# Cross attention of an encoder layer: the row norm as the exponential's factor, row sums a block later, output projection with 416 moving columns

## The diff under test

The queries are no longer scaled: ScalarE rounds them straight from PSUM and VectorE takes the low part from there. The row's factor enters as the `scale` of the exponential, and VectorE multiplies the negated maxima by it in two small operations a head. For the first norm the diagonal and its spread are gone. The last row sums of that norm come after `xq(0)`, those of the next norm one block later. `o_hi` and `o_lo` become one tile `o_pair`, `xo` uses `paired`, and so `x2` is added up by two VectorE operations instead of one.

```diff
...
@@ -748,6 +747,8 @@
                 pool.wait_ge(row_mean, 2 * n + 2)
+                if n == 1:
+                    pool.wait_ge(x_exp, 2 * X_HEADS)
                 for q, (q0, r) in enumerate(QT):
...
@@ -995,17 +996,15 @@
                         sums += 1
-            for m in range(sums, KT - 1):
-                row_sums(m, 0, WIN, sq2)
 
             def xq(m, parts=range(KT)):
                 b = XQ0 + m
                 if parts[0] == 0:
                     blocks_split(pe, b)
                     if m >= 6:
-                        pe.wait_ge(q_scaled, m - 1)
+                        pe.wait_ge(q_split, m - 1)
                     elif m >= 4:
-                        pe.wait_ge(q_scaled, m - 3)
+                        pe.wait_ge(q_split, m - 3)
                     elif m < 2:
@@ -1018,8 +1017,8 @@
                 pe.wait_ge(q_split, 2 * h + 2)
-                if h < 2:
-                    pe.wait_ge(q_scaled, h + 3)
+                if h == 0:
+                    pe.wait_ge(q_split, 3)
                 if h >= 2:
...
@@ -1053,26 +1050,22 @@
                     if m == 0:
-                        pe.wait_ge(q_scaled, KT)
+                        pe.wait_ge(q_split, KT)
                     elif m in (2, 3):
                         pe.wait_ge(x_exp, 2 * m + 2)
                     elif m >= 4:
                         pe.wait_ge(x2_done, m - 3)
                 pe.wait_ge(o_split, k0 + count)
-                w = [z[:, b % RING, :, :] for z in (blk_hi, blk_lo)]
-                ins = three(late_banks[m % 4][:, 0:WIN], [((w[0][:, k, :], w[1][:, k, :]), (o_hi[:, k, :], o_lo[:, k, :])) for k in range(k0, k0 + count)],
-                            first=k0 == 0, last=k0 + count == KT)
+                ins = paired(b, late_banks[m % 4], o_pair, WIN, k0, count, k0, first=k0 == 0, last=k0 + count == KT)
                 if k0 + count == KT:
                     ins.then_inc(xo_done, 1)
 
 
             xq(0)
-            xq(1, range(KT // 2))
-            row_sums(KT - 1, 0, WIN, sq2)
-            xq(1, range(KT // 2, KT))
-            xq(2, range(KT // 2))
-            spread_rows(0)
-            xq(2, range(KT // 2, KT))
+            for m in range(sums, KT):
+                row_sums(m, 0, WIN, sq2)
+            xq(1)
+            xq(2)
             xq(3)
@@ -1098,12 +1091,11 @@
                 xo(m, 6, 2)
-            row_sums(0, 1, WIN, sq2)
             for m in range(3, KT):
                 xo(m, 0, KT // 2)
-                row_sums(m - 2, 1, WIN, sq2)
+                row_sums(m - 3, 1, WIN, sq2)
                 xo(m, KT // 2, KT // 2)
-            row_sums(KT - 2, 1, WIN, sq2)
+            row_sums(KT - 3, 1, WIN, sq2)
 
@@ -1119,6 +1111,7 @@
                 if n == 0:
+                    row_sums(KT - 2, 1, WIN, sq2)
                     row_sums(KT - 1, 1, WIN, sq2)
@@ -1318,13 +1311,9 @@
 
-            def spread_out():
-                act.wait_ge(row_spread, 1)
-                nc.scalar.copy(row_scale[:, :], ps_t[0][:, 0:WIN]).then_inc(row_ready, 1)
-
             def q_high(m):
-                act.wait_ge(q_scaled, m + 1)
-                nc.scalar.mul(q_hi[:, m, :], raw[:, m % 2, :], X_SCALE).then_inc(q_hi_done, 1)
+                act.wait_ge(xq_done, m + 1)
+                nc.scalar.mul(q_hi[:, m, :], xq_bank(m)[:, 0:WIN], X_SCALE).then_inc(q_hi_done, 1)
                 if m:
@@ -1335,7 +1324,7 @@
                     nc.scalar.activation(x_prob[0:r, h % 2, q, :], x_banks[h % 2][0:r, q * N_MEM:(q + 1) * N_MEM], ACT.Exp,
-                                         bias=neg_max[0:r, c:c + 1], accum_out=row_sum[0:r, c:c + 1]).then_inc(x_exp, 1)
+                                         bias=neg_max[0:r, c:c + 1], scale=sub_rstd[0:r, q:q + 1], accum_out=row_sum[0:r, c:c + 1]).then_inc(x_exp, 1)
 
...
@@ -1625,6 +1613,8 @@
                     nc.vector.tensor_scalar(sub_ms[0:r, q:q + 1], bank[0:r, 0:1], 1.0 / D, EPS, ALU.mult, ALU.add).then_inc(row_mean, 1)
+                if n == 0:
+                    return
                 dve.wait_ge(row_rstd, 2 * n + 2)
@@ -1649,21 +1639,24 @@
             def q_low(m):
-                dve.wait_ge(xq_done, m + 1)
-                if m == 0:
-                    dve.wait_ge(row_ready, 1)
-                if m >= 2:
-                    dve.wait_ge(q_split, m - 1)
-                nc.vector.tensor_tensor(raw[:, m % 2, :], xq_bank(m)[:, 0:WIN], row_scale[:, :], ALU.mult).then_inc(q_scaled, 1)
                 dve.wait_ge(q_hi_done, m + 1)
-                nc.vector.scalar_tensor_tensor(q_lo[:, m, :], raw[:, m % 2, :], X_SCALE, f32(q_hi[:, m, :]), ALU.mult, ALU.subtract).then_inc(q_split, 1)
+                nc.vector.scalar_tensor_tensor(q_lo[:, m, :], xq_bank(m)[:, 0:WIN], X_SCALE, f32(q_hi[:, m, :]), ALU.mult, ALU.subtract).then_inc(q_split, 1)
 
             def cross_max(h):
+                nonlocal steps
                 dve.wait_ge(x_score, h + 1)
                 for q, (_, r) in enumerate(QT):
                     c = 2 * h + q
                     nc.vector.tensor_reduce(neg_max[0:r, c:c + 1], x_banks[h % 2][0:r, q * N_MEM:(q + 1) * N_MEM], AX.X, ALU.max,
-                                            negate=True).then_inc(x_max, 1)
+                                            negate=True).then_inc(dve_step, 1)
+                steps += 2
+                dve.wait_ge(dve_step, steps)
+                if h == 0:
+                    dve.wait_ge(row_rstd, 2)
+                for q, (_, r) in enumerate(QT):
+                    c = 2 * h + q
+                    nc.vector.tensor_scalar(neg_max[0:r, c:c + 1], neg_max[0:r, c:c + 1], sub_rstd[0:r, q:q + 1], None, ALU.mult).then_inc(x_max, 1)
 
...
@@ -1708,17 +1701,17 @@
                 dve.wait_ge(xo_done, m + 1)
-                nc.vector.tensor_tensor(x2[:, m, :], late_banks[m % 4][:, 0:WIN], x1[:, m, :], ALU.add).then_inc(x2_done, 1)
+                add_up(x2[:, m, :], late_banks[m % 4], WIN, x1[:, m, :], x2_done)
                 if m < KT - 1:
                     block_lo(XO0 + m + 4)
                 dve.wait_ge(h2_hi, m + 1)
                 nc.vector.scalar_tensor_tensor(h_lo[:, m, :], x2[:, m, :], gain(G_FFN, m), f32(h_hi[:, m, :]), ALU.mult, ALU.subtract).then_inc(h2_split, 1)
             row_scales(1)
             dve.wait_ge(late_in, 32)
-            dve.wait_ge(row_spread, 2)
+            dve.wait_ge(row_spread, 1)
 
             nc.vector.tensor_tensor(row_scale[:, :], ps_t[0][:, 0:WIN], mask[:, :], ALU.mult).then_inc(row_ready, 1)
-            dve.wait_ge(row_ready, 2)
+            dve.wait_ge(row_ready, 1)
 
...
```

More of the change, by code:

```diff
@@ L358, in build @@
         q_hi, q_lo = at("q_hi", [P, KT, WIN], F32R, 143), at("q_lo", [P, KT, WIN], F32R, 149.5)
-        o_hi, o_lo = at("o_hi", [P, KT, WIN], F32R, 156), at("o_lo", [P, KT, WIN], F32R, 162.5)
+        o_pair = at("o_pair", [P, KT, 2, WIN], F32R, 156)
         x2 = at("x2", [P, KT, WIN], F32, 169)
         x_prob = at("x_prob", [P, 2, 2, N_MEM], F32, 175.5)
-        raw = at("raw", [P, 2, WIN], F32, 207)
         row_scale = at("row_scale", [P, WIN], F32, 208.75)
@@ L446, in build @@
             sem(n) for n in ("row_squared", "row_summed", "row_mean", "row_rstd", "row_diag", "row_spread", "row_ready"))
-        xq_done, q_scaled, q_hi_done, q_split = sem("xq_done"), sem("q_scaled"), sem("q_hi_done"), sem("q_split")
+        xq_done, q_hi_done, q_split = sem("xq_done"), sem("q_hi_done"), sem("q_split")
         x_score, x_max, x_exp, x_inv, x_scaled, x_turned, xt_hi, xt_split, x_mixed, o_hi_done, o_split = (
@@ L984, in spread_rows @@
             def spread_rows(n):
-                pe.wait_ge(row_diag, 2 * n + 2)
+                pe.wait_ge(row_diag, 2 * n)
                 for q0, r in QT:
@@ L1031, in cross_turn @@
                 pe.wait_ge(x_scaled, 2 * h + 2)
-                if h == 0:
-                    pe.wait_ge(row_ready, 1)
                 if h >= 2:
@@ L1348, in o_high @@
                     act.wait_ge(x_mixed, 2 * h + e + 1)
-                    nc.scalar.copy(o_hi[:, 2 * h + e, :], (ps_m, ps_o)[e][:, 0:WIN]).then_inc(o_hi_done, 1)
+                    nc.scalar.copy(o_pair[:, 2 * h + e, 0, :], (ps_m, ps_o)[e][:, 0:WIN]).then_inc(o_hi_done, 1)
             block_hi(XQ0 + 4)
-            spread_out()
             for m in range(4):
@@ L1680, in o_low @@
                     dve.wait_ge(o_hi_done, 2 * h + e + 1)
-                    nc.vector.tensor_tensor(o_lo[:, 2 * h + e, :], (ps_m, ps_o)[e][:, 0:WIN], f32(o_hi[:, 2 * h + e, :]), ALU.subtract).then_inc(o_split, 1)
+                    nc.vector.tensor_tensor(o_pair[:, 2 * h + e, 1, :], (ps_m, ps_o)[e][:, 0:WIN], f32(o_pair[:, 2 * h + e, 0, :]), ALU.subtract).then_inc(o_split, 1)
             for m in range(4):
@@ L1754, in _ @@
             row_scales(2)
-            dve.wait_ge(row_spread, 3)
+            dve.wait_ge(row_spread, 2)
             dve.wait_ge(y_gained, KT)
```

## The program it belongs to

```python
x = x + concat(d_out, g_out) @ w_out                  # output of self attention
h = rmsnorm(x, norm_xattn_g)
q = (h @ w_xq).reshape(B, S, 4, 256)
mk, mv = split((rmsnorm(mem, norm_mem_g) @ w_xkv).reshape(B, 256, 2, 4, 256))
s = einsum('bshd,bmhd->bhsm', q, mk) * 256 ** -0.5
o = einsum('bhsm,bmhd->bshd', softmax(s), mv).reshape(B, S, 1024)
x = x + o @ w_xo
h = rmsnorm(x, norm_ffn_g)
u = h @ w_up                                          # then conv of 3 taps, silu(a) * b, w_down
```

## Where the time went without the edit

| what | value |
|---|---|
| median of three runs | 611.28 us (610.1 to 611.61) |
| the profiled execution's own time | 612.45 us |
| span of its slowest core | 610.9 us (cores from 602.7 to 610.9) |
| PE busy, whole span | 558.8 us (91%) |
| DVE / ACT / POOL busy, whole span | 433.8 / 355.0 / 242.6 us |
| mean granted TensorE clock, this core | 0.977 |
| PE busy, 352 to 412 us | 54.44 of 60 us |
| PE busy, 412 to 440 us | 28.00 of 28 us |

### Profiler output for the unedited kernel

How to read it: one execution, slowest core, us unless ns; L and a number is a source line. 1 busy time by engine, 2 the same in 40 slices (tenths; PEclk the granted TensorE clock), 3 DMA queues, 4 the chain that set the end, 5 groups by cost and what they waited for, 6 DMA issues and landing times.

```text
span 610.9 us, 14472 instructions; the slowest of 8 cores (602.7 to 610.9 us)
## 1 busy us (share of the span) xinstructions
PE 558.8 (91%) x4502; PEld 542.7 (89%) x4502; DVE 433.8 (71%) x866; ACT 355.0 (58%) x779; POOL 242.6 (40%) x480
## 2 busy tenths in 40 slices
PE   1888999999998698899999899899999999999993
PEld 1788999999997697799998898899999999999993
DVE  3777674655757739887776657655799999996642
ACT  4687555554566627576665544555666666665540
POOL 3588785786847745622221013500122333320000
PEclk9999999999999969899999989999999999999996
DMA  8661030110101153323523463347366666657731
GB/s 215 215 195 62 28 94 28 54 53 28 53 28 28 62 172 103 105 70 104 160 80 100 113 172 114 96 137 207 112 201 207 206 200 192 202 186 224 220 93 55
DMA packets 25338, 76.01 MB, mean 124 GB/s; under 512 B 3632, under 2 KB 6704, under 8 KB 25136
## 3 DMA queue, kind: packets, MB, share of 16 engines
q1 hardware_dynamic: 25264, 75.09, 40.6%
HBM read 74.24 MB, written 0.84 MB: 123 GB/s over the span
## 4 chain that ended last, share of the span: by engine, by line
PE 56%; DVE 20%; issue 11%; POOL 6%; ACT 2%; DMA 1%; DVEq 1%; SPq 0%; POOLq 0%; ACTq 0%
DVE blk_lo L1538 6%; PE bank L807 6%; PE bank L808 6%; PE bank L809 6%; PE bank L863 6%; DVE conv L1732 4%; PE bank L780 4%; PE bank L782 3%; PE bank L781 3%; PE bank L864 3%; PE turned L926 2%; PE ps_o L953 2%; DVE up L1740 2%; DMA w_raw_first<-in_w_in_units 1%; PE ps_s L780 1%
## 5 line engine op out<-in xcount | busy, mean ns | idle before, releaser
L1538 DVE TENSOR_TENSOR blk_lo<-blk_raw,blk_hi 128x1024 fp32r<-128x1024 f32 (+1 forms) x104 | 125.0, 1205 | 19.5 <-ACT blk_hi L1207 19.1
L1207 ACT CAST blk_hi<-blk_raw 128x1024 fp32r<-128x1024 f32 (+1 forms) x108 | 110.3, 1023 | 26.9 <-PE bank L864 15.0
L807 PE MATMUL bank<-wkv_hi,xk_hi 128*128 128x256 f32 x320 | 94.7, 296 | 12.3 <-DVE xk_lo L1429 11.1
L808 PE MATMUL bank<-wkv_lo,xk_hi 128*128 128x256 f32 x320 | 91.8, 287 | 0.0
L809 PE MATMUL bank<-wkv_hi,xk_lo 128*128 128x256 f32 x320 | 91.8, 287 | 0.0
L807 PEld LDWEIGHTS bank<-wkv_hi,xk_hi 128*128 128x128 f32 x320 | 62.5, 195 | 13.6 <-issue 12.6
L769 POOL TENSOR_TENSOR gated<-conv 128x206 f32<-128x206 f32 x22 | 34.0, 1545 | 84.4 <-DVE conv L1734 72.4
L808 PEld LDWEIGHTS bank<-wkv_lo,xk_hi 128*128 128x128 f32 x320 | 62.7, 196 | 0.7
L780 PE MATMUL bank<-h_hi,blk_hi 128*128 128x208 f32 x224 | 62.8, 280 | 0.0
L809 PEld LDWEIGHTS bank<-wkv_hi,xk_lo 128*128 128x128 f32 x320 | 62.6, 196 | 0.0
L782 PE MATMUL bank<-h_hi,blk_lo 128*128 128x208 f32 x224 | 62.4, 278 | 0.0
(11 more groups left out here) (266 smaller groups left out, 1880.5 us busy)
## 6 DMA issues: line engine op xcount, KB each, us to landing
blk_raw<-in_blocks SPq DMA_DIRECT2D x100, 512.0 KB, 4.6
w_raw<-in_w_in_units SPq DMA_DIRECT2D x20, 384.0 KB, 3.4
x_raw<-in_x_turned SPq DMA_DIRECT2D x8, 512.0 KB, 7.9
blk_raw<-in_blocks SPq DMA_DIRECT2D x8, 384.0 KB, 4.2
w_raw_first<-in_w_in_units SPq DMA_DIRECT2D x4, 384.0 KB, 7.3
x_raw<-in_mem_turned SPq DMA_DIRECT2D x2, 512.0 KB, 5.2
mem_raw<-in_mem_turned SPq DMA_DIRECT2D x1, 1024.0 KB, 6.9
xq_raw<-in_window_turned SPq DMA_DIRECT2D x1, 832.0 KB, 12.1
```

The lines of the kernel that those rows point to most:

```text
L807: nc.tensor.matmul(out, x[0][:, k, :], w_hi[:, k, :], start=k == 0, stop=False)
L808: nc.tensor.matmul(out, x[0][:, k, :], w_lo[:, k, :], start=False, stop=False)
L1207: nc.scalar.copy(blk_hi[:, b % RING, 0:k, :], blk_raw[:, b % RAWS, 0:k, :]).then_inc(blk_hi_done, 1)
L1538: nc.vector.tensor_tensor(blk_lo[:, b % RING, 0:k, :], blk_raw[:, b % RAWS, 0:k, :], f32(blk_hi[:, b % RING, 0:k, :]), ALU.subtract).then_ ...
```

## Timing with the edit

The kernel now needs 1.0% less time.

The changed kernel takes 605.3 us (median of six, 602.84 to 607.55) against 611.33 us for the kernel before (median of six beside it, 610.1 to 612.43). The ratio is 0.9896, with a 95% interval of 0.9877 to 0.9915: about 6 us faster, clear of noise. The profiled execution took 603.73 us, its slowest core 602.2 us.

The account below looks back on a forecast made before the run. TensorE's fixed order was taken to bound the kernel, with three waits set by VectorE and ScalarE chains. Terms 1.9 + 2.0 + 0.8 + 0.5 + 1.3 = 6.5 us, less 0.7, gave 5.8 us: 605.5 us, range 602.5 to 608.8.

Parts of the forecast that it names:

- forecast as 4.4 us: Third query block to first output projection block: the terms of 1.9, 2.0 and 0.5 us taken together.
- The diagonal and the spread: Before the spread: PE's 1.49 us wait for the diagonal goes, with about 0.4 us of spreading matmuls; 1.9 us.
- The late queries: Wait for the turned probabilities, 1.98 us: queries split as each projection ends start that chain several microseconds earlier; 2.0 us.
- the small waits behind: Behind the scores: small waits of PE give 0.5 us.
- The row sums behind `xq(0)`: `xq(0)` fills the 1.10 us wait for squares, then waits a little for the last normed tile; 0.8 us.
- The paired projection: Output projection `xo`: fewer matmuls save PE time, partly lost to waits, `xo`'s own small one included; credited 1.3 us.
- PE's saving: Output projection: 0.30 us per paired k-tile against 0.335 us for three matmuls, 64 times; 2.2 us of PE time.
- The wait ahead of `w_up`: Behind the output projection: the first `w_up` block should wait some 2 us for the last low parts.
- The forecast chain time of 2.24 us a tile: One tile's sum, rounding and low part, taken from `w_out`; eight outlast PE's paired blocks remaining after `xo(0)`.
- The 0.7 us taken off for a wait that reappears: No place named: 0.7 us subtracted from the 6.5 us sum for a wait that reappears, leaving 5.8 us.
- what this stage ends earlier reaches the end: Behind 412 us: PE is full there, so time gained in this stage should reach the kernel's end.
- The danger named, a fall of the clock ahead of `w_up`: Behind `xo`: longer tile chain idles PE, clock halves for several blocks of matmuls; 614 us, chance of slower 0.05.

## Looking back

### Why the prediction was right, and where its steps missed

The prediction of 605.5 us (602.5 to 608.8) met the measured 605.3 us; its terms did not all meet theirs.

**The main cause.** The first norm's factor no longer passes through a diagonal, a spread and the queries, so PE loses the wait for the diagonal, the spreading matmuls and the wait for the turned probabilities. Between the third query block and the first output projection block the median core went from 30.69 to 25.60 us. That gain of 5.1 us was forecast as 4.4 us. Its larger part, 3.0 us, came from two VectorE instructions that stalled beside GpSimd, which the prediction did not see. The change without its paired projection took 606.45 us, 0.94% below the kernel before (0.78 to 1.09%); the paired projection alone, put into the kernel before, made no difference to the time that can be measured (ratio 0.999, 0.9977 to 1.0002).

**The diagonal and the spread, forecast as 1.9 us.** With both put back into the changed kernel, read by nothing, the stretch grew from 25.60 to 27.8 us on the cores whose clock held: 2.2 us. What was missed is the clock: every core paid another 1.6 us at the half clock, there or behind a later wait, and the time went to 609.89 us.

**The late queries, forecast as 2.0 us and 0.5 us for the small waits behind.** The rest of the stretch, 30.69 - 27.8 = 2.9 us. The mechanism I gave was incomplete: I read the lateness as the length of the chain. On the slowest core of the kernel before, the two diagonal pieces took 2.47 us together and one low part of a query 2.44 us where its fellows took 0.38 us, each beside a GpSimd subtraction of 2.35 to 2.40 us. With GpSimd merely held back past them, the kernel before took 608.4 us (ratio 0.9945, 0.9922 to 0.9968), the pieces 0.45 and 0.38 us, and the stretch 27.71 us. So 3.0 us of the 5.1 us could be had without changing the arithmetic, and 2.1 us are left for the rest of the path. The change got the 3.0 us because it removed one of the stalled instructions and let the other read its input from PSUM: in the changed kernel a low part of a query took 0.37 us in the middle of such a subtraction.

The Trainium skill, "SBUF — State Buffer", section "SBUF: two separate sides", says that VectorE and GpSimd share one port pair under an exclusive lock. Whichever starts first holds it for its whole instruction, and the other blocks; on VectorE's side this concerns operations in a two-port mode and, against a GpSimd operation that reads SBUF, those with two SBUF inputs. The trace agrees: 2.47 us beside the subtraction and 0.45 us without it, 2.44 and 0.38 us for the low part. It agrees the other way round too: with GpSimd held back, a subtraction that started while VectorE made a block's low part took 3.12 us instead of 2.35 us.

**The row sums behind `xq(0)`, forecast as 0.8 us.** This step failed in its mechanism. The first query block was to fill the 1.1 us wait for squares and to wait only a little itself. On seven of eight cores of the changed kernel it waits 0.8 us before it starts and 0.5 us for its last normed tile, 1.3 us in all. On cores whose clock held, the stretch from the end of `w_out` to the third query block got longer, from 7.8 us (all ten such cores with the 1.1 us wait, in the kernel before and the two variants with its order there) to 8.33 us. The median core still went from 9.42 to 8.34 us, because the granted clock fell there on two cores and no longer on six. With two of those row sums moved alone, the kernel before took 8.32 us there on all eight cores, without a fall, and became 0.21% faster (0.11 to 0.31%). So the gain is the clock's, and that it came near the forecast 0.8 us is luck.

**The paired projection, credited with 1.3 us.** Here two sizes were off. PE's saving was put at 2.2 us and measured 1.90 us (26.63 us without the pairing, 24.73 us with it). The wait ahead of `w_up` was put at some 2 us and is 0.9 us. The forecast chain time of 2.24 us a tile was exact, as the chain that ended last shows for the low parts of the changed kernel (start, duration):

```profile
405.67 0.42 DVE h_lo L1708
...
407.89 0.43 DVE h_lo L1708
...
410.14 0.43 DVE h_lo L1708
```

Net, the pairing is worth 0.4 to 0.8 us of PE's time (median sum 67.11 against 66.75 us, 67.1 against 66.35 us on the cores whose clock held), so the credit was too high for the pairing. The next norm's row sums, a block later, give more: from `xo(0)` to the third `w_up` block the kernel without pairing takes 26.63 + 6.54 = 33.2 us against 28.08 + 6.17 = 34.3 us before, 1.1 us, because PE no longer waits for squares inside the projection. Together they gave 1.9 us on cores whose clock held (34.3 to 32.4 us). Put into the kernel before by itself, the pairing made PE wait 2.4 us for squares instead of 1.7 us, and on three of eight cores the clock fell there; on the other five the same stretch was 1.4 us shorter.

The Trainium skill, "TensorE: Matmul & The Clock Gate", section "Back-to-back issue gap", gives N/2.4 ns plus 2.5 ns as the gap of an isolated matmul at full clock, and says that at small N this is too low where each matmul has its weight load. An estimate from that formula is 265 ns for a paired k-tile and 267 ns for three matmuls, which would make the pairing worth 0.2 us over 64 k-tiles. The trace has 0.30 us and about 0.335 us a k-tile, and 1.90 us in all, and the measurement decides.

**The 0.7 us taken off for a wait that reappears.** The prediction named no place for it. A wait did come up that the sum had not counted: ahead of and in `xq(0)` 1.3 us instead of the 0.3 us that was left there. On the profiled core it is 0.7 us, and no other new wait stands between 352 and 440 us but the 0.9 us ahead of `w_up`.

**From the stage to the time.** The prediction held that what this stage ends earlier reaches the end. From the end of `w_out` to the third `w_up` block, the core of the kernel before that kept its clock throughout took 72.70 us, and the four such cores of the changed kernel 66.34 us: 6.4 us, where the sum was 6.5 us. But its terms missed on both sides: 5.1 us for the waits of the queries instead of 4.4 us, a loss of 0.6 us instead of a gain of 0.8 us for the first row sums, 1.9 us instead of 1.3 us for the projection. That the sum met the stage is in part luck, and so is the 0.7 us taken off, which brought the forecast to 5.8 us where the time fell by 6.0 us (0.9877 to 0.9915, so 5.2 to 7.5 us). The median core's stage, falls of the clock included, is 74.37 - 66.75 = 7.6 us shorter in the two profiled executions. There it did reach the end: the median core's whole span went from 609.7 to 601.9 us, and these two executions took 612.45 and 603.73 us, 8.7 us apart. They are not the median ones: the first lies above all six counted for the kernel before, the second is the second fastest of six. Which falls of the clock the other executions had, no trace shows.

**The danger named, a fall of the clock ahead of `w_up`,** came on two of eight cores of the changed kernel: 9.3 us instead of 7.7 us from `w_up` block 0 to 2, that is 1.6 us, not enough to turn the outcome.

### What to carry to other kernels

When PE waits for a short VectorE instruction, compare that instruction's duration with its fellows' before you shorten the chain: here two stalls beside GpSimd's subtractions made 3.0 of 5.1 us, and holding GpSimd back gave them for two lines of code. A factor that is constant along a row can often ride on a later operation that is there anyway (here the exponential's scale), which takes its whole path off the critical chain. Compare a stretch on cores whose clock held in both kernels: by the median core the later row sums gained 1.1 us, and on those cores they lost 0.6 us. Fewer matmuls pay only if the chain of each tile on the other engines fits into the shorter block: 1.90 us less of PE work became 0.4 to 0.8 us.

### What the runs showed of the hardware that I had not expected

The clock: PE's short waits can cost more than they last. In the kernel before, seven of eight cores waited 1.1 us for squares; where the granted clock then fell from 2.4 to 1.2 GHz, 208-column matmuls started 0.21 us apart instead of 0.11, and the stretch up to the third query block took 9.42 or 11.04 us instead of 7.8 us on the one core that had the 1.1 us wait and kept its clock. So a fall cost 1.6 us, or 3.3 us on the two cores where the clock stayed low twice as long, and not every core with the same wait had one.

A fall can also be free. In the kernel before, four cores fell behind the diagonal's wait and took 9.15 us instead of 7.5 us up to the first scores, but then waited only 0.35 us instead of 2.0 us for the turned probabilities: all eight cores took 30.67 to 30.72 us in all. The later start kept the fourth query's low part out of most of GpSimd's subtraction: it took 0.81 to 0.83 us on these four cores and 2.44 us on the four others. Once the change had removed that slack, the diagonal put back cost its wait and the fall as well.

The stall reaches only some instructions. In the changed kernel GpSimd subtracts from 370.21 to 372.61 us. VectorE's timeline there:

```profile
371.85 0.37 DVE L1643 SCALAR_TENSOR_TENSOR q_lo<-ps_s,q_hi 128x208 fp32r<-128x208 f32 x1 [2.31 <-ACT q_hi L1316]
372.14 1.55 DVE L1526 TENSOR_TENSOR blk_lo<-blk_raw,blk_hi 128x1024 fp32r<-128x1024 f32 x1
```

The low part of the query, which reads one input from PSUM, takes its usual 0.37 us in the middle of it. The block's low part, with both inputs in SBUF, takes 1.55 us where others take 1.21 to 1.23 us, and ends 1.08 us after GpSimd does.
